# The chunked recurrence as one unrolled stage, with a step's preparation placed beside the levels of the step before it

## The diff under test

Both loops become one unrolled stage. While step i does its levels, step n = i + 1 is prepared: its sums in level 1, its products of the keys (and, for the tokens, of the queries) in level 2, L in levels 2 and 3, the transposes of L in levels 4 and 5, all in the odd banks, which the levels no longer use (both products of a level now go to the even bank). The mask of level 0 stays on DVE; I minus the masked matrix, and the transposed form of it (made from L and the other direction's mask, so its transpose and copy go), move to GpSimd. The tiles of a step have two sets; one set lies on the memory of uT, which is written to DRAM in the stage ahead and read back during the last step. Of the context steps the query products are left out. The copies of the keys and columns to tiles of the stage go. In the diff, ea, eb, er and L of a step are its tiles from own or lent; want(n) is true from the third step on; toks and col pick a step's tokens and columns.

```diff
...
-def scan_step(nc, g, name, cf, cb, qkvT, oacc, want_o):
...
+def scan_stage(nc, g, qkvT, oacc, uT, kept):
+    STEPS = [(i, NC - 1 - i) for i in range(NC)] + [(i, 2 * NC + NT - 1 - i) for i in range(NC, NC + NT)]
+    NSTEP, TOP = len(STEPS), LEVELS - 1
+    BT = [(b, b // 2, b % 2) for b in range(4)]
+    B4 = [P, 4, P]
+    with Stage(nc, "sc", ["gr", "dif", "abs", "e", "er", "kk", "kq", "L", "A1", "A2", "qd", "bv", "p0", "xm", "x0", "tm", "t0",
+                          "pP", "pm", "pX", "x", "pT", "t", "ks", "r", "u", "us", "o", "oe", "kv", "S"], pool_dma=[("back", 1)]) as st:
...
+        own = [st.sb(name, [P, 4, 4, P]) for name in ("ea", "eb", "er", "L")]
+        X2 = st.sb("X", [P, 4, 4, P])
+        Pm = st.sb("Pm", [P, 4, 4, P])
...
+        lent = [nc.alloc_sbuf_tensor_at("sc_lent_" + name, [P, 4, 4, P], F32, offset=uT.base + 4 * 4 * P * 4 * n)
+                for n, name in enumerate(("ea", "eb", "er", "L"))]
+        X1 = g.gates[:, 0:2, :].rearrange("p a (b j n) -> p (a b) j n", j=4, n=P)
...
+        idb = g.ident[:, None, :].to_broadcast(B4)
+        def tiles(n):
+            return own if n % 2 else lent
...
+        def X(n):
+            return X2 if n % 2 else X1
...
+        @blk.gpsimd
+        def _(pool):
+            def ahead(n):
+                m = 4 * (n - NC)
+                for b, d, h in BT:
+                    if want(n):
+                        pool.wait_ge(s["e"], 4 * n + b + 1)
+                        nc.gpsimd.tensor_tensor(eb(n)[:, b], ea(n)[:, b], g.cum[:, d:d + 1, :].to_broadcast(B4), ALU.mult).then_inc(s["A1"], 1)
+                for b, d, h in BT:
+                    if want(n):
+                        pool.wait_ge(s["er"], m + b + 1)
+                        q = qkvT[:, 2 * h:2 * h + 2, toks(n, d)]
+                        for r in range(2):
+                            nc.gpsimd.tensor_tensor(er(n)[:, b, r::2, :], er(n)[:, b, r::2, :], q, ALU.mult).then_inc(s["qd"], 1)
+                for b, d, h in BT:
+                    pool.wait_ge(s["L"], 16 * n + 4 * b + 4)
+                    if want(n):
+                        pool.wait_ge(s["A1"], m + b + 1)
+                    mask = g.lev[:, 1 - d, 0:1, :].to_broadcast(B4)
+                    nc.gpsimd.tensor_tensor(ea(n)[:, b], L(n)[:, b], mask, ALU.mult).then_inc(s["tm"], 1)
+                    pool.wait_ge(s["tm"], 4 * n + b + 1)
+                    nc.gpsimd.tensor_tensor(ea(n)[:, b], idb, ea(n)[:, b], ALU.subtract).then_inc(s["t0"], 1)
+                for b, d, h in BT:
+                    pool.wait_ge(s["xm"], 4 * n + b + 1)
+                    nc.gpsimd.tensor_tensor(X(n)[:, b], idb, X(n)[:, b], ALU.subtract).then_inc(s["x0"], 1)
+            ahead(0)
+            for i in range(NSTEP):
+                if i == NSTEP - 1:
+                    pool.wait_ge(s["kv"], 4 * i)
+                    for half in range(2):
+                        pool.dma_start((uT.hi, uT.lo)[half][:, :, :], kept[half]).then_inc(s["back"], 16)
+                if i:
+                    pool.wait_ge(s["r"], 16 * i)
+                for d in range(2):
+                    beta = g.cols[:, 0, STEPS[i][d], d * NV:(d + 1) * NV, None].to_broadcast([P, 8, P])
+                    nc.gpsimd.tensor_tensor(bv[:, d], qkvT[:, 2 * NQK:, toks(i, d)], beta, ALU.mult).then_inc(s["bv"], 1)
+                if i + 1 < NSTEP:
+                    ahead(i + 1)
+            pool.wait_ge(s["back"], 32)
+        @blk.tensor
+        def _(pe):
+            def sums(n, b):
+                if n > 1:
+                    pe.wait_ge(s["S"], 16 * (n - 2) + 4 * b + 4)
+                for j in range(4):
+                    last = nc.tensor.matmul(PS4[:, 2 * b + 1, j, :], g.selrow[:, 4 * b + j, :], g.gcT[:, toks(n, b // 2)], start=True, stop=True)
+                last.then_inc(s["gr"], 1)
+            def keys(n, d):
+                pe.wait_ge(s["dif"], 4 * n + d + 1)
+                if want(n):
+                    pe.wait_ge(s["er"], 4 * (n - NC) + d + 1)
+                for j in range(4):
+                    k = qkvT[:, NQK + j, toks(n, d)]
+                    last = nc.tensor.matmul(PS4[:, 2 * d + 1, j, :], k, k, start=True, stop=True)
+                last.then_inc(s["kk"], 1)
+            def queries(n, d):
+                pe.wait_ge(s["dif"], 4 * n + d + 3)
+                pe.wait_ge(s["er"], 4 * (n - NC) + d + 3)
+                for j in range(4):
+                    last = nc.tensor.matmul(PS4[:, 2 * d + 5, j, :], qkvT[:, NQK + j, toks(n, d)], qkvT[:, j, toks(n, d)], start=True, stop=True)
+                last.then_inc(s["kq"], 1)
+            def turn(n, b):
+                pe.wait_ge(s["L"], 16 * n + (16 if b else 8))
+                if want(n) and b >= 2:
+                    pe.wait_ge(s["A2"], 4 * (n - NC) + 2 * (b - 1))
+                if not want(n):
+                    pe.wait_ge(s["dif"], 4 * n + b + 1)
+                for j in range(4):
+                    last = nc.tensor.transpose(PS4[:, 2 * b + 1, j, :], L(n)[:, b, j, :], g.ident[:, :])
+                last.then_inc(s["p0"], 1)
+            for b in range(4):
+                sums(0, b)
+            for d in range(2):
+                keys(0, d)
+            for b in range(4):
+                turn(0, b)
+            for i in range(NSTEP):
+                n, m = i + 1, 4 * (i - NC)
+                ahead = n < NSTEP
+                for lv in range(1, LEVELS):
+                    for b in range(4):
+                        if lv == 1:
+                            pe.wait_ge(s["x0"], 4 * i + b + 1)
+                            if i and want(i - 1):
+                                pe.wait_ge(s["oe"], m - 4 + b + 1)
+                        else:
+                            pe.wait_ge(s["x"], 4 * (TOP * i + lv - 2) + b + 1)
+                            pe.wait_ge(s["t"], 4 * ((TOP - 1) * i + lv - 2) + b + 1)
+                        for j in range(4):
+                            last = nc.tensor.matmul(PS4[:, 2 * b, j, :], L(i)[:, b, j, :], X(i)[:, b, j, :], start=True, stop=True)
+                        last.then_inc(s["pP"], 1)
+                    if ahead and lv == 1:
+                        sums(n, 0)
+                        sums(n, 1)
+                    if ahead and lv == 4:
+                        turn(n, 0)
+                        turn(n, 1)
+                    if ahead and lv == 5:
+                        turn(n, 2)
+                        turn(n, 3)
+                    for b in range(4):
+                        pe.wait_ge(s["pm"], 4 * (TOP * i + lv - 1) + b + 1)
+                        if lv == 1:
+                            pe.wait_ge(s["t0"], 4 * i + b + 1)
+                        for j in range(4):
+                            last = nc.tensor.matmul(PS4[:, 2 * b, j, :], ea(i)[:, b, j, :], Pm[:, b, j, :], start=True, stop=True)
+                        last.then_inc(s["pX"], 1)
+                    if ahead and lv == 1:
+                        sums(n, 2)
+                        sums(n, 3)
+                    if ahead and lv == 2:
+                        for d in range(2):
+                            keys(n, d)
+                        for d in range(2):
+                            if want(n):
+                                queries(n, d)
+                    if lv < TOP:
+                        for b in range(4):
+                            pe.wait_ge(s["x"], 4 * (TOP * i + lv - 1) + b + 1)
+                            for j in range(4):
+                                last = nc.tensor.transpose(PS4[:, 2 * b, j, :], X(i)[:, b, j, :], g.ident[:, :])
+                            last.then_inc(s["pT"], 1)
+                for b, d, h in BT:
+                    pe.wait_ge(s["x"], 4 * (TOP * (i + 1) - 1) + b + 1)
+                    if i:
+                        pe.wait_ge(s["S"], 16 * (i - 1) + 4 * b + 4)
+                    for j in range(4):
+                        last = nc.tensor.matmul(PS4[:, 2 * b, j, :], qkvT[:, NQK + (4 * h + j) // 2, toks(i, d)], g.S[:, 4 * b + j, :],
+                                                start=True, stop=True)
+                    last.then_inc(s["ks"], 1)
+                for b, d, h in BT:
+                    pe.wait_ge(s["r"], 16 * i + 4 * b + 4)
+                    if ahead:
+                        pe.wait_ge(s["xm"], 4 * n + b + 1)
+                    for j in range(4):
+                        last = nc.tensor.matmul(PS4[:, 2 * b + 1, j, :], X(i)[:, b, j, :], Pm[:, b, j, :], start=True, stop=True)
+                    last.then_inc(s["u"], 1)
...
         @blk.scalar
         def _(act):
...
+            def queries_decay(n):
                 for b in range(4):
+                    act.wait_ge(s["gr"], 4 * n + b + 1)
+                    nc.scalar.activation(er(n)[:, b], PS4[:, 2 * b + 1, :, :], ACT.Exp).then_inc(s["er"], 1)
+            def decay(n):
+                for b in range(4):
+                    act.wait_ge(s["dif"], 4 * n + b + 1)
```

(234 more changed lines are left out.)

## The computation

```python
gc = jnp.cumsum(blocks(log_g), axis=-1)
decay = jnp.exp(jnp.where(incl, gc[..., :, None] - gc[..., None, :], -jnp.inf))
kk = jnp.einsum('bhnid,bhnjd->bhnij', kc, kc)
lower = jnp.where(strict, bc[..., :, None] * kk * decay, 0.0)
rhs = jnp.concatenate([bc[..., None] * vc, (bc * jnp.exp(gc))[..., None] * kc], axis=-1)
sol = lax.linalg.triangular_solve(jnp.eye(CHUNK, dtype=f32) + lower, rhs,
                                  left_side=True, lower=True, unit_diagonal=True)
u_new, w = sol[..., :DV], sol[..., DV:]
qk = jnp.einsum('bhnid,bhnjd->bhnij', qc, kc) * decay
...
def step(S, xs):
    u_c, w_c, qk_c, qd_c, kd_c, ge_c = xs
    u = u_c - jnp.einsum('bhck,bhkv->bhcv', w_c, S)
    o = jnp.einsum('bhck,bhkv->bhcv', qd_c, S) + jnp.einsum('bhij,bhjv->bhiv', qk_c, u)
    S = jnp.exp(ge_c)[..., None, None] * S + jnp.einsum('bhck,bhcv->bhkv', kd_c, u)
    return S, o
```

## The kernel as it stood

| | before |
|---|---|
| time, median of 3 runs | 4142.16 us |
| the profiled execution's own time | 4153.59 us |
| its span | 4151.8 us |
| PE busy in the span | 3650.8 us (88%) |
| DVE busy | 2748.2 us (66%) |
| ACT busy | 1992.6 us (48%) |
| POOL (GpSimd) busy | 329.9 us (8%) |
| granted clock of TensorE, mean | 0.926 |

### One profiled run, no edit

How to read it: one execution, slowest core, us unless ns; L and a number is a source line. 1 busy time by engine, 2 the same in 40 slices (tenths; PEclk the granted TensorE clock), 3 DMA queues, 4 the chain that set the end, 5 groups by cost and what they waited for, 6 DMA issues and landing times. The chain is left out here.

```text
span 4151.8 us, 50573 instructions
## 1 busy us (share of the span) xinstructions
PE 3650.8 (88%) x18633; PEld 3077.7 (74%) x18633; DVE 2748.2 (66%) x3226; ACT 1992.6 (48%) x2607; POOL 329.9 (8%) x339
## 2 busy tenths in 40 slices
PE   4999999899974999999999993858799987778998
PEld 2779999868763888888888883746588765667876
DVE  4776666637345999999999996567555234854333
ACT  4533323223124888888888883248322221753222
POOL 0021111100001000000000001020000001100000
PEclk8989999999976999999999997879899998899999
DMA  4342000037226999999999994610356322012321
GB/s 159 104 163 81 1 0 0 16 141 259 102 94 226 365 379 381 383 386 380 380 379 379 379 379 170 213 32 31 104 170 191 103 82 52 31 41 71 102 89 69
DMA packets 264716, 733.57 MB, mean 177 GB/s; under 512 B 35918, under 2 KB 141038, under 8 KB 212086
## 3 DMA queue, kind: packets, MB, share of 16 engines
q1 hardware_dynamic: 250984, 681.45, 45.2%
q0 software_dynamic: 8704, 32.52, 2.3%
q10 hardware_dynamic: 4896, 17.83, 1.1%
HBM read 684.44 MB, written 52.80 MB: 178 GB/s over the span
## 5 line engine op out<-in xcount | busy, mean ns | idle before, releaser
L1977 DVE TENSOR_TENSOR ex_WP_lo<-ex_W,ex_WP_hi 128x2048 fp32r<-128x2048 f32 x408 | 919.2, 2287 | 45.0 <-ACT ex_WP_hi L1902 40.2
L1902 ACT CAST ex_WP_hi<-ex_W 128x2048 fp32r<-128x2048 f32 x408 | 766.3, 1910 | 181.3 <-PE PS L73 180.5
L71 PE MATMUL PS<-ex_WP_hi,ex_xT_hi 128*128 128x512 f32 x1088 | 428.9, 394 | 16.7 <-DVE ex_WP_lo L1977 8.4
L73 PE MATMUL PS<-ex_WP_hi,ex_xT_lo 128*128 128x512 f32 x1088 | 425.9, 391 | 0.0
L72 PE MATMUL PS<-ex_WP_lo,ex_xT_hi 128*128 128x512 f32 x1088 | 425.8, 391 | 0.0
L71 PE MATMUL PS<-lhT_hi,fu_WP_hi 128*128 128x512 f32 x704 | 281.2, 399 | 23.0 <-DVE fu_WP_lo L2639 23.0
L72 PE MATMUL PS<-lhT_lo,fu_WP_hi 128*128 128x512 f32 x704 | 279.0, 396 | 0.0
L73 PE MATMUL PS<-lhT_hi,fu_WP_lo 128*128 128x512 f32 x704 | 278.4, 395 | 0.0
L71 PEld LDWEIGHTS PS<-ex_WP_hi,ex_xT_hi 128*128 128x128 f32 x1088 | 205.7, 189 | 62.3 <-issue 17.4
L73 PEld LDWEIGHTS PS<-ex_WP_hi,ex_xT_lo 128*128 128x128 f32 x1088 | 205.5, 189 | 43.4
L72 PEld LDWEIGHTS PS<-ex_WP_lo,ex_xT_hi 128*128 128x128 f32 x1088 | 205.7, 189 | 40.8
(11 more groups left out here) (548 smaller groups left out, 8289.1 us busy)
## 6 DMA issues: line engine op xcount, KB each, us to landing
ex_W<-in_w_gate SPq DMA_DIRECT2D x136, 1024.0 KB, 7.3
ex_W<-in_w_up SPq DMA_DIRECT2D x136, 1024.0 KB, 7.7
ex_W<-in_w_down SPq DMA_DIRECT2D x136, 1024.0 KB, 8.1
ringb<-in_w_gu SPq DMA_DIRECT2D x88, 512.0 KB, 4.1
ringb<-in_w_mod SPq DMA_DIRECT2D x72, 512.0 KB, 5.2
ringa<-in_w_mod SPq DMA_DIRECT2D x56, 512.0 KB, 5.4
s_ybuf<-x_sb SPq DMA_DIRECT2D x1, 24576.0 KB, 64.8
ringb<-in_w_down SPq DMA_DIRECT2D x44, 512.0 KB, 3.5
```

The source lines that it names most:

```text
L71: nc.tensor.matmul(out, lhs.hi, rhs.hi, start=start, stop=False)
L73: return nc.tensor.matmul(out, lhs.lo, rhs.hi, start=False, stop=stop)
L1902: nc.scalar.copy(WP.hi[:, c % RP], W[:, c % RAW]).then_inc(s["hi"], 1)
L1977: nc.vector.tensor_tensor(WP.lo[:, c % RP], W[:, c % RAW], WP.hi[:, c % RP].bitcast(F32), ALU.subtract).then_inc(s["lo"][c % RP], 1)
```

## Timing with the edit

Change in run time: -1.7%.

The kernel now takes 4075.98 us (median of 4 runs, 4074.89 to 4079.76) where the kernel before took 4145.31 us beside it (median of 4 runs): ratio 0.9834, 95% interval 0.9817 to 0.9852, or 69.3 us off. The forecast was 4083 us.

What follows compares the result with a forecast made beforehand. TensorE was taken to pace the levels, a chain through all engines the heads: 21.6 - 8.9 = 12.7 us a step, five about 65, plus perhaps 2 for the pause, less about 5 and a few for the first step: 59 off, 4083 us, range 4066 to 4106.

Steps and rivals of the forecast that it cites:

- TensorE has no gap in the levels, so moved matmuls cost their full price: Inside the levels TensorE sets the pace without a gap, so moved matmuls lengthen them, by about 8.9 us a step.
- 80 records: Matmuls moved into the levels: sums 32, key and query products 16 each, transposes of L 16; about 8.9 us, 7.1 without queries.
- Five heads of about 21.6 us go: Chain from the last renewal of S to level 1's first matmul, 21.6 us, leaves the path for five of six steps.
- the pause between the two loops: The pause between the kernel's two loops goes as well, worth perhaps 2 us.
- The first step is delayed by 5 us, and some more by the write of uT: GpSimd makes both first-level forms in sequence, unhidden in the first step: about 5 us; uT's write perhaps a few more.
- the forecast's 59 us: Expected net gain of the whole kernel: 59 us off, giving 4083 us.
- the side work: Next step's preparation on TensorE beside the levels, about 8.9 us a step, 7.1 us without queries.
- The strongest way to the other side: DVE stretched by GpSimd: GpSimd beside the levels stretches some ten DVE operations a step: 17 us a step lost, about 4165 us; slower 0.04.

## Review

### Why the prediction was right, and what its sum left out

**The main cause.** The kernel lost 69.3 us of 4145.31 because the head of a step (sums, decays, key and query products, L, level 0), a chain through all engines during which TensorE waited or ran slowly (in front of the sixth step it was busy 17.8 of 21.6 us, at a mean granted clock of 0.68), no longer stands between two steps but runs beside the levels of the step in front. In the two traces the recurrence shrinks from 544.6 to 473.9 us, 70.7 us. Where a step prepares nothing (the last one), the distance from its predecessor's first product of keys and S to its own falls by 22.9 us: 21.6 us of head and 1.3 us of overlap with the renewal of S. That the place is the cause, and not the new code, was shown twice: with the preparation issued behind the tail again the same unrolled stage, with the same instructions, took 4174.81 us, 25 us more than before the change; and the old steps only written out, without overlap, took 4145.66 us against 4149.44, a ratio of 0.9995 (0.9985 to 1.0004).

**"TensorE has no gap in the levels, so moved matmuls cost their full price": right.** The forecast put 80 records at 8.9 us a step. Measured, in the fifth step: level 1 grew from 8.89 to 13.19 us with the sums, level 2 to 12.47 us with the key and query products, and levels 4 and 5 to 9.77 us each with the transposes of L, 9.6 us in all. The 0.7 us more are the sums: 4.30 us for 32 records, where 32 records of the levels take 3.57. Issuing the sums twice made the kernel 31 us slower, so there is no free place for them; 17.9 us of it (five steps of 3.57) are the records, and the rest goes with a fall of the clock, told below. The Trainium skill says in "TensorE: Matmul & The Clock Gate", LDWEIGHTS (loading the stationary operand), that the number of rows doesn't shorten a weight load, only the columns count. The trace agrees: a load of 16 rows took 181 to 187 ns at the full clock, one of 128 rows 192 ns, and 16 records with 16 rows took 1.98 us, 16 with 128 rows 1.78.

**"Five heads of about 21.6 us go": right.** Read one by one in the old trace, from the end of the last renewal of S to the first matmul of level 1, the five heads between the steps took 22.6, 22.5, 22.3, 21.2 and 21.6 us (the first from 363.09 to 385.64, the last from 729.63 to 751.22), 110.0 us together. The forecast had 110, with 2 us for the pause between the two loops among it. Against this the levels of all six steps grew from 312.6 to 357.5 us, 44.9 us: 7.3 us in the first step (53.7 to 60.9 us) and 9.6 us in each of four others, less 0.9 us because some old steps began level 1 slowly (its first 32 records took 4.46 us in the third step, 3.74 in the sixth).

**"The first step is delayed by 5 us, and some more by the write of uT": mis-sized.** GpSimd's chain does hold the first level 1 back (TensorE waits 6.99 us for it), but the head of the old first step had delays of its own: from the first sums to level 1 it took 18.8 us (277.40 to 296.20), now 19.9 us (275.44 to 295.34). So 1.1 us were lost, not some 8. The write of uT delayed the first difference of the sums by about 0.7 us (it starts 2.2 us after the first sums, before the change 1.5 us). The two rows after the change:

```profile
277.62 1.91 DVE L1327 TENSOR_TENSOR sc_lent_ea<-PS,cols 128x512 f32<-128x512 f32 x3 [3.00 <-DMA s_kept<-uT_lo]
...
295.34 5.21 PE L1225 MATMUL PS<-gates,sc_lent_L 128*128 128x128 f32 x32 [6.99 <-POOL gates L1154]
```

Reading uT back during the last step cost nothing that shows: the next stage's first matmul came 7.8 us after the end of S, before the change 7.6.

**What the sum left out.** In the old kernel the next step could begin only after S was renewed; now level 1 starts under the last renewal. From the first product of keys and S to level 1 it is 17.9 us in a token step, where before S alone ended after 19.2 us; in a context step, which makes no output, 11.9 and 13.2. Five times 1.33 us make 6.7 us, and with a wait for S put in front of level 1 the distance from step to step grew by 1.5 us, five of them by 7.6 (one execution, 4086.04 us). Put together from the traces: 110.0 for the heads, plus 6.7 for S, less 44.9 in the levels and 1.1 in the first head, is 70.7 us, which is what the recurrence lost. So the forecast's 59 us were short by 6.7 for S and 6.9 for the first step, and 2.1 too high for the side work (42.8 us booked, 44.9 measured).

**"The strongest way to the other side: DVE stretched by GpSimd": it did not come.** GpSimd was busy 29 to 30 us of a full step, and the masks on DVE took 677 to 693 ns, as before. The old trace already held the distinction that I missed. Beside GpSimd's product of er (287.80 to 294.69 us) the masks, which read PSUM and SBUF, took 2.49 us for four, while the subtraction with two operands in SBUF took 4.15 us for four, and GpSimd's product 6.89 us instead of the 5.53 of the next step; in other steps a single subtraction took up to 2.42 us:

```profile
287.80 6.89 POOL L1145 TENSOR_TENSOR sc_er<-sc_er,qkvT 128x256 f32<-128x256 f32 x8
288.69 2.49 DVE L1239 TENSOR_TENSOR sc_Pm<-PS,gates 128x512 f32<-128x512 f32 x4 [0.17 <-PE PS L1178]
291.09 4.15 DVE L1247 TENSOR_TENSOR gates<-ident,sc_Pm 128x512 f32<-128x512 f32 x4
```

The change gave that subtraction to GpSimd and left DVE only operations with an operand in PSUM. The Trainium skill states in "SBUF — State Buffer", SBUF: two separate sides, that DVE and GpSimd share one pair of ports, locked for a whole instruction, and that a DVE operation with two inputs in SBUF needs it against a GpSimd operation that reads SBUF. The trace agrees: the subtraction was stretched and the masks beside the same GpSimd work weren't.

**A rival that the traces bound and no run isolates: the clock.** In the five old heads the mean granted clock was 0.68 to 0.76 (0.50, which is 1.2 GHz, from 732 to 742 us), over whole steps 0.92 to 0.94; now it is 1.00 (2.4 GHz) from the second step to the end of the recurrence. So a part of each head was slow matmuls. TensorE was busy 86.2 of the 110.0 us of the five heads; at the pace of the levels the 96 records of a head would take 10.7 us (an estimate from 3.57 us for 32), 54 us for five, so at most some 33 of the 110 us can be the clock. It is probably less: in the old steps written out, a head whose sums took 4.11 us lasted 19.4 us, and one whose sums took 6.53 us lasted 21.0. The high clock came with the place: with the preparation behind the tail again the mean in the last head was 0.70. What the clock alone is worth stays open.

### What to carry to other kernels

Where one engine is gapless in a stage, and waits or runs slowly in the chain between two stages, move the chain beside the stage and book its work on that engine at full price: the gain is the length of the chain less that work, here 21.6 - 9.6 us a step. Book also what the removed barrier held back (here the renewal of the state under the next step's first matmuls), and read the price of the pieces that can't be hidden (the first head) from the old head, not from zero. Look which operands stretch an operation beside a helper engine: here GpSimd's 29.3 us a step stretched no mask of DVE, and each DVE operation of the new stage has an operand in PSUM.

### What the runs showed of the hardware

A busy TensorE can still lose its clock. With the sums (weights of 16 rows) issued 32 records in a row, and twice in a level, the granted clock fell in each step that did so; in the fifth from 1.00 to means of 0.64 and 0.59 in two stretches, at a busy share of 100%, and the 32 records of the second product took 6.1 us instead of 3.8. With 16 in a row, in two halves around the second product of level 1, as the changed kernel issues them, it stayed at 1.00.

One group of 32 in a row is enough to see it. With the preparation put behind the tail the sums of a step are issued in one piece, and in all four token steps the 16 records of the key products right behind them took 3.7 us instead of 1.95. In front of the sixth step (the sums, then the key products; the third number from the end is the granted clock):

```profile
743.82:747.58 3.76, 3.76 (x33) 3.64 (x32) 2.66 (x7) 1.79 (x3) 0.00 (x0) 1.00 0.00 0
747.58:751.10 3.52, 3.52 (x18) 3.52 (x17) 2.64 (x8) 3.35 (x6) 1.56 (x2) 0.52 0.00 0
```

That speaks for issuing the sums in two halves. Whether the few rows of the weights bring the fall about, or something else in these stretches, was not tried.
